# Expert stage of a one-core transformer block: three y banks, one bank for the dots, another order of VectorE and ScalarE in each half step

## The chip, the cores and the metric

The kernel runs on one core of a Trainium2 chip. The metric is the device time of one execution in microseconds (us). The engines of the core work in parallel and meet only through semaphores: TensorE (PE; its weight loads are shown as PEld), VectorE (DVE), ScalarE (ACT), GpSimd (POOL) and SyncE (SP), which issues most of the transfers. TensorE writes only to the accumulation memory, of which this stage uses eight banks of 128 x 512 float32.

## What is computed

One layer on 1024 tokens of width 1024: a mixer of three kinds of attention, then a feed-forward layer in which each token picks experts out of 16384. The change lies in that last part alone:

```python
def peer_block(hb, w_q, keys, u, v):
    """hb (T,D) -> (T,D): sum_h sum_{e in top-k(h)} softmax(score)_e * v_e * gelu(u_e . x)."""
    ...
    g = jax.nn.softmax(best_s, axis=-1)
    act = jax.nn.gelu(jnp.einsum('thkd,td->thk', u[idx], hb, preferred_element_type=F32), approximate=False)
    return jnp.einsum('thk,thkd->td', (g * act).astype(v.dtype), v[idx])
```

## The kernel before

The mixer, the projections, the routing (which token picks which expert with what gate) and the building of a dense gate matrix come first and take 1790 us of the profiled execution. Then `experts` runs, which is what the change touches. It treats the tokens in two ways. The first 512 tokens (`NA` = 4 tiles of 128) take the sparse way: each has 128 picks, GpSimd fetches row after row of v with an indirect transfer into `ring`, ScalarE multiplies a half row by its weight into the bank `prod`, and VectorE adds that to `total` (`add_row`). The other 512 tokens (`TBD`) take the dense way: all 16384 experts in 128 chunks of 128. For chunk n the dots u.x are 24 matmuls into a bank of `dots`; ScalarE applies Gelu there; VectorE multiplies by the gates g (`weigh`); then `whi` (rounded, ScalarE) and `wlo` (the rest, VectorE) are made from the same bank. All operands are split so, into a rounded high and a low part: `uhi`, `ulo`, `vhi`, `vlo`.

A stage s is two chunks, 2s and 2s + 1; there are 64 stages, and each has two half steps c = 0, 1. In a half step TensorE does the dots of chunk 2s + c and then, for the stage before, four of the eight output products of six matmuls each: two that go to y banks, one that is accumulated over all stages in a `held` bank and never taken out, and a third for a y bank. With 24 + 24 matmuls a half step has 48, a stage 96. Six of eight products per stage are so added to `total` by VectorE (`add`). The half step of VectorE holds, before: `low_v` (two operations on halves), `weigh`, the first add, one row add, `low_u` (two), a row add, `wlo`, a row add, the second add, two row adds, the third add, three row adds: seventeen operations, and once per stage the small product `ex_present` that makes the weights of the next rows. In the first two stages another, simpler order is used.

The order on each engine is written out by hand in the functions `stage` and does not change at run time; the first two and the last two stages are written out, the others are a loop of two stages. The waits that matter:

- TensorE may write y bank n % 2 when the add two products back is done (`y_added`), and dots bank c when `wlo` of two chunks back is done.
- ScalarE may write `prod` when the row add two back is done (`row_added`), and rounds v (`vhi`) first in each half step.
- SyncE loads, per half step, u for four chunks ahead when `ulo` frees the buffer, then g for two chunks ahead when `weigh` is done, then v for two chunks ahead when `vlo` is done. At the entry it loads u for chunks 2 and 3, then waits for the stores of the gate matrix, then loads g for chunks 0 and 1.

## Time and profile before

| | us |
|---|---|
| timed, median of 3 | 3216.74 (3216.42 to 3217.35) |
| profiled execution, span | 3492.1 |
| of it, up to the first dots of the expert stage | 1790 |
| of it, expert stage and tail | 1702 |

The timed runs and the profiled one are executions of the same program; the profiled one is recorded instruction by instruction, and only its span is known, 275 us above the timed median. The profile lists for each engine what it executed and when; an idle time in front of an instruction is put down to the engine or transfer whose signal came last. Where that signal has no source in the record it says "remote" or "issue". The ends of matmuls are modelled, their starts are recorded. Lines such as L2142 are those of the kernel before.

### The profile page before, as it was taken

The numbers are of one execution on the slowest core, as the hardware profiler recorded it, in microseconds if no ns is written. First come the engines' busy times: TensorE is split into PE (matmuls) and PEld (weight loads), VectorE is DVE, ScalarE is ACT, GpSimd is POOL, SyncE is SP. The second block draws the span as 40 slices with busy tenths as digits, with TensorE's granted clock in tenths as the row PEclk, the third lists the DMA queues.
The fourth block names the chain that finished last, engine by engine and source line by source line (L and its number), as shares of the span: only waits on it lengthen the run. The fifth ranks groups of instructions, "written<-read, shape, count | busy, mean of one in ns | idle before, by whom it ended". The sixth has DMA issues, their size and how long they took to land.

```text
span 3492.1 us, 49503 instructions
## 1 busy us (share of the span) xinstructions
PE 3192.0 (91%) x14956; PEld 2577.3 (74%) x14956; DVE 2453.1 (70%) x5180; ACT 1676.2 (48%) x2260; POOL 1545.0 (44%) x1329
## 2 busy tenths in 40 slices
PE   6999889979999999999989988898998899889986
PEld 3799556768888878888867777676777677777765
DVE  4631555536888886666638888788887787878878
ACT  2210244323333244444436666666666666666655
POOL 2000335134333233333346666566666666666653
PEclk8999789989999999999999999999999999999998
DMA  5610000223323234544567878787777778778877
GB/s 203 211 52 24 16 25 1 79 86 106 111 88 110 81 116 160 208 163 168 199 228 253 273 257 279 246 273 258 265 262 264 249 264 268 257 263 267 270 246 243
DMA packets 325789, 645.32 MB, mean 185 GB/s; under 512 B 169264, under 2 KB 170688, under 8 KB 322752
## 3 DMA queue, kind: packets, MB, share of 16 engines
q1 hardware_dynamic: 233280, 337.63, 29.0%
q0 software_dynamic: 91264, 272.96, 23.2%
q10 hardware_dynamic: 1152, 33.55, 2.3%
q8 instruction: 51, 0.84, 0.1%
q14 instruction: 42, 0.34, 0.0%
HBM read 568.52 MB, written 75.50 MB: 184 GB/s over the span
## 4 chain that ended last, share of the span: by engine, by line
PE 26%; DVE 14%; issue 12%; another core or an unknown queue 5%; ACT 4%; DVEq 1%; ACTq 0%; DMA 0%; SPq 0%
PE ga_dots L1470 8%; DVE total L2266 6%; PE ex_y L2142 5%; PE ex_dots L2132 4%; PE ga_dots L1474 4%; PE gm_prod L1929 3%; DVE total L2235 3%; ACT ex_vhi L2202 2%; PE ex_dots L2135 2%; DVE px_ulo L1520 2%; DVE ex_wlo L2223 1%; DVE ex_vlo L2223 1%; ACT ex_prod L2183 1%; DVE ex_dots L2246 1%
## 5 line engine op out<-in xcount | busy, mean ns | idle before, releaser
L2183 ACT ACTIVATE ex_prod<-ex_ring,ex_present 128x512 f32<-128x512 f32 x1024 | 693.3, 686 | 542.3 <-DVE total L2266 366.9
L2102 POOL DMA_INDIRECT ex_ring<-peer_v_dram,sp_row x512 | 537.6, 1050 | 472.2 <-ACT ex_prod L2183 345.2
L2266 DVE TENSOR_TENSOR total<-total,ex_prod 128x512 f32<-128x512 f32 x1016 | 671.3, 682 | 22.2 <-ACT ex_prod L2183 11.6
L2097 POOL DMA_INDIRECT ex_pick<-act_scratch,sp_place x512 | 492.7, 962 | 177.0 <-issue 156.2
L1460 POOL TENSOR_TENSOR px_ulo<-px_u,px_uhi 128x1024 fp32r<-128x1024 f32 x128 | 310.2, 2426 | 549.6 <-ACT px_uhi L1454 549.4
L2142 PE MATMUL ex_y<-ex_vhi,ex_whi 128*128 128x512 f32 x768 | 321.2, 418 | 150.0 <-DVE total L2235 134.4
L2132 PE MATMUL ex_dots<-h_hi_b,px_uhi 128*128 128x512 f32 x1024 | 421.2, 411 | 4.2 <-PEq L1887 4.1
L2132 PE MATMUL ex_dots<-h_lo_b,px_uhi 128*128 128x512 f32 x1024 | 417.1, 407 | 0.0
L2235 DVE TENSOR_TENSOR total<-total,ex_y 128x512 f32<-128x512 f32 x378 | 258.2, 683 | 210.6 <-remote 163.9
L1987 DVE TENSOR_SCALAR gm_b_hot<-gm_iota,second_T,gate_T 128x128 f32<-128x128 f32 x512 | 258.5, 575 | 169.3 <-PE gm_prod L1929 166.5
L2142 PE MATMUL ex_y<-ex_vhi,ex_wlo 128*128 128x512 f32 x768 | 313.6, 408 | 6.8 <-issue 6.7
L2142 PEld LDWEIGHTS ex_y<-ex_vhi,ex_whi 128*128 128x128 f32 x768 | 147.8, 192 | 228.8 <-DVE total L2235 176.5
L2142 PE MATMUL ex_y<-ex_vlo,ex_whi 128*128 128x512 f32 x768 | 311.9, 406 | 4.3 <-issue 4.2
L2135 PE MATMUL ex_dots<-h_hi_b,px_ulo 128*128 128x512 f32 x1024 | 255.1, 390 | 5.9 <-issue 5.7
L2132 PEld LDWEIGHTS ex_dots<-h_hi_b,px_uhi 128*128 128x128 f32 x1024 | 207.6, 203 | 52.2 <-issue 5.0
L2132 PEld LDWEIGHTS ex_dots<-h_lo_b,px_uhi 128*128 128x128 f32 x1024 | 205.9, 201 | 46.2
L1470 PE MATMUL ga_dots<-h_hi_a,px_uhi 128*128 128x512 f32 x576 | 229.9, 399 | 0.0
L2135 PEld LDWEIGHTS ex_dots<-h_hi_b,px_ulo 128*128 128x128 f32 x1024 | 192.0, 188 | 46.8 <-issue 7.3
L1470 PE MATMUL ga_dots<-h_lo_a,px_uhi 128*128 128x512 f32 x576 | 224.5, 390 | 0.0
L2223 DVE SCALAR_TENSOR_TENSOR ex_vlo<-ex_vhi,px_v 128x512 fp32r<-128x512 f32 x256 | 165.8, 689 | 35.2 <-ACT ex_vhi L2202 25.9
L2142 PEld LDWEIGHTS ex_y<-ex_vhi,ex_wlo 128*128 128x128 f32 x768 | 150.7, 196 | 42.3 <-issue 9.7
L1520 DVE SCALAR_TENSOR_TENSOR px_ulo<-px_uhi,px_u 128x512 fp32r<-128x512 f32 x256 | 164.9, 686 | 18.5 <-ACT px_uhi L1515 18.5
(299 smaller groups left out, 6450.4 us busy)
## 6 DMA issues: line engine op xcount, KB each, us to landing
px_u<-peer_u_dram SPq DMA_DIRECT2D x256, 512.0 KB, 3.6
px_v<-peer_v_dram SPq DMA_DIRECT2D x128, 512.0 KB
gate_scratch<-gm_out ACTq DMA_DIRECT2D x8, 4096.0 KB, 11.9
ex_g<-gate_scratch SPq DMA_DIRECT2D x128, 256.0 KB
act_scratch<-ga_act SPq DMA_DIRECT2D x72, 256.0 KB, 2.1
w_in_raw<-w_ada_dram SPq DMA_DIRECT2D x64, 256.0 KB, 4.1
act_scratch<-ra_act SPq DMA_DIRECT2D x56, 256.0 KB, 2.2
w_ada_half<-w_ada_dram SPq DMA_DIRECT2D x4, 2048.0 KB, 14.0
```

Of the source, the lines that this page charges most:

```text
L1460: eng.tensor_tensor(self.ulo[:, c], self.u[:, c], self.uhi[:, c].bitcast(F32), ALU.subtract).then_inc(self.ulo_ready, 1)
L1470: self.nc.tensor.matmul(self.ps[:, c], self.uhi[:, c, kk], b[:, kk], start=kk == 0 and b is self.hi, stop=False)
L1987: last = nc.vector.tensor_scalar(b_hot[:, g % 2, t], iota[:], second_T[:, token], gate_T[:, token], ALU.is_equal, ALU.mult)
L2097: nc.gpsimd.indirect_dma_start(weights[:, i:i + 1], None, places, bass.IndirectOffsetOnAxis(ap=picks[:, i:i + 1], axis=0)).then_inc(pick_i ...
L2102: nc.gpsimd.indirect_dma_start(ring[:, i], None, rows, bass.IndirectOffsetOnAxis(ap=which[:, RING * s + i:RING * s + i + 1], axis=0)).then ...
L2132: nc.tensor.matmul(dots[:, c], uhi[:, c, kk], b[:, kk], start=kk == 0 and b is hi, stop=False)
L2135: mm = nc.tensor.matmul(dots[:, c], ulo[:, c, kk], hi[:, kk], start=False, stop=kk == KD - 1)
L2142: mm = nc.tensor.matmul(dst, w[:, b, c, t * P:(t + 1) * P], x[:, b, c, half * HALF:(half + 1) * HALF], start=opens and c == 0 and w is whi ...
L2183: nc.scalar.activation(prod[:, h], ring[:, i, h * HALF:(h + 1) * HALF], ACT.Copy, scale=present[:, b, i:i + 1]).then_inc(prod_ready, 1)
L2223: return nc.vector.scalar_tensor_tensor(dst, high.bitcast(F32), -1.0, full, ALU.mult, ALU.add)
L2235: nc.vector.tensor_tensor(dst, dst, y[:, n % 2], ALU.add).then_inc(y_added, 1)
L2266: nc.vector.tensor_tensor(total[:, t, at], total[:, t, at], prod[:, h], ALU.add).then_inc(row_added, 1)
```

## The change

In `experts`: the y products rotate over three banks instead of two, and the dots have one bank instead of two, so that the number of banks stays eight. TensorE therefore waits before dots(n) for `wlo` of chunk n - 1, and before a y product for the add three products back. The third add of a half step is executed in the half step after it (`sums(2)` in c = 1, `carried` in c = 0 of the next stage); as the first one of these has nothing to add to, a memset of that part of `total` stands in its place. The order of the operations in a half step changes on ScalarE and VectorE: Gelu and `weigh` come first, `wlo` before `ulo`, and v is rounded after the fourth row product (ScalarE) and the fifth row add (VectorE). The special order of the first two stages is gone. On SyncE g is loaded as soon as `weigh` is done, then u, then v; at the entry the wait for the stores and the two loads of g come ahead of the loads of u for chunks 2 and 3.

```diff
@@ experts
+    YB = 3
-        dots = ps("ex_dots", [P, 2, TBD])
+        dots = ps("ex_dots", [P, TBD])
-        y = ps("ex_y", [P, 2, HALF])
+        y = ps("ex_y", [P, YB, HALF])
@@ SyncE
+                stream.stores_done(sp)
+                for c in range(2):
+                    load_g(c, c)
                 for c in range(2):
                     sp.wait_ge(stream.ulo_ready, c + 1)
                     stream.load_u(sp, 2 + c, c)
-                stream.stores_done(sp)
-                for c in range(2):
-                    load_g(c, c)
...
                         n = 2 * s + c
+                        if not last or n + 2 < CH:
+                            sp.wait_ge(weighted, n + 1)
+                            load_g(n + 2, c)
                         if not last:
                             sp.wait_ge(ulo_ready, n + 3)
                             stream.load_u(sp, n + 4, c)
                         if not last or n + 2 < CH:
-                            sp.wait_ge(weighted, n + 1)
-                            load_g(n + 2, c)
                             sp.wait_ge(vlo_ready, n + 1)
                             stream.load_v(sp, n + 2, c)
@@ TensorE
                     if not first:
-                        pe.wait_ge(wlo_ready, n - 1)
+                        pe.wait_ge(wlo_ready, n)
...
                             product(held[:, part], b, part, opens, closes).then_inc(held_ready, 1)
-                            pe.wait_ge(y_added, ADDED * s + n - 1)
-                        elif not opens or n >= 2:
-                            pe.wait_ge(y_added, ADDED * s + n - 1)
-                        product(y[:, n % 2], b, HELD + n, True, True).then_inc(y_ready, 1)
+                        if not opens or n >= YB:
+                            pe.wait_ge(y_added, ADDED * s + n + 1 - YB)
+                        product(y[:, n % YB], b, HELD + n, True, True).then_inc(y_ready, 1)
@@ ScalarE
+                        act.wait_ge(dots_ready, n + 1)
+                        nc.scalar.activation(dots[:], dots[:], ACT.Gelu).then_inc(gelu_ready, 1)
+                        products(c, 0, 1)
+                        act.wait_ge(weighted, n + 1)
+                        nc.scalar.activation(whi[:, b, c], dots[:], ACT.Copy).then_inc(whi_ready, 1)
+                        products(c, 1, 2)
+                        if not last or n + 2 < CH:
+                            split_u(n + 2, c, s + 1)
+                        products(c, 2, 4)
                         act.wait_ge(v_in[c], 16 * s + 16)
                         if not first:
                             act.wait_ge(y_ready, ADDED * s - ADDED)
                         nc.scalar.activation(vhi[:, b, c], v[:, c], ACT.Copy).then_inc(vhi_ready, 1)
...
+                        products(c, 4, 8)
@@ VectorE
+                def carried(s, b, first):
+                    if not first:
+                        add(s - 2, b, ADDED - 1, False)
+                    elif b:
+                        nc.vector.memset(total[:, NT - 1, HALF:], 0.0).then_inc(cleared, 1)
+                        dve.wait_ge(cleared, 1)
...
+                        weigh(s, c)
+                        if c:
+                            sums(2)
+                        else:
+                            carried(s, b, first)
+                        rows(c, 0, 1)
+                        low_weights(s, b, c)
+                        rows(c, 1, 2)
+                        sums(3 * c)
+                        if not last or n + 2 < CH:
+                            low_u(n + 2, c)
+                        rows(c, 2, 4)
+                        sums(3 * c + 1)
+                        rows(c, 4, 5)
                         if not first:
                             dve.wait_ge(y_ready, ADDED * s - ADDED)
                         low_v(s, b, c)
...
                         rows(c, 5, 8)
...
                     add_row(ST - 1, j, False)
+                    if j == 0:
+                        carried(ST, 0, False)
```

VectorE, one half step near the end of the stage (`ex_vlo` is the rounding rest of v, `ex_dots<-ex_g` is `weigh`, `total<-total,ex_y` an add from a y bank, `total<-total,ex_prod` a row add). Before:

```order
L2255 TENSOR_TENSOR ex_present<-ex_pick,sp_gate 128x8
L2223 SCALAR_TENSOR_TENSOR ex_vlo<-ex_vhi,px_v 128x512 x2
L2246 SCALAR_TENSOR_TENSOR ex_dots<-ex_g,ex_dots 128x512
L2235 TENSOR_TENSOR total<-total,ex_y 128x512
L2266 TENSOR_TENSOR total<-total,ex_prod 128x512
L1520 SCALAR_TENSOR_TENSOR px_ulo<-px_uhi,px_u 128x512 x2
L2266 TENSOR_TENSOR total<-total,ex_prod 128x512
L2223 SCALAR_TENSOR_TENSOR ex_wlo<-ex_whi,ex_dots 128x512
L2266 TENSOR_TENSOR total<-total,ex_prod 128x512
L2235 TENSOR_TENSOR total<-total,ex_y 128x512
L2266 TENSOR_TENSOR total<-total,ex_prod 128x512 x2
L2235 TENSOR_TENSOR total<-total,ex_y 128x512
```

Changed:

```order
L2262 TENSOR_TENSOR ex_present<-ex_pick,sp_gate 128x8
L2253 SCALAR_TENSOR_TENSOR ex_dots<-ex_g,ex_dots 128x512
L2235 TENSOR_TENSOR total<-total,ex_y 128x512
L2273 TENSOR_TENSOR total<-total,ex_prod 128x512
L2223 SCALAR_TENSOR_TENSOR ex_wlo<-ex_whi,ex_dots 128x512
L2273 TENSOR_TENSOR total<-total,ex_prod 128x512
L2235 TENSOR_TENSOR total<-total,ex_y 128x512
L1520 SCALAR_TENSOR_TENSOR px_ulo<-px_uhi,px_u 128x512 x2
L2273 TENSOR_TENSOR total<-total,ex_prod 128x512 x2
L2235 TENSOR_TENSOR total<-total,ex_y 128x512
L2273 TENSOR_TENSOR total<-total,ex_prod 128x512
L2223 SCALAR_TENSOR_TENSOR ex_vlo<-ex_vhi,px_v 128x512 x2
```

The rounding of v has moved from ahead of `weigh` to behind the fifth row add, `wlo` from behind `ulo` to ahead of it, and the first add is now that of the half step before.

ScalarE at the entry of the stage, where there are no output products yet (`px_uhi` and `ex_vhi` are the rounded u and v, `ex_dots<-ex_dots` is Gelu). Before:

```order
L1515 ACTIVATE px_uhi<-px_u 128x1024
L2202 ACTIVATE ex_vhi<-px_v 128x1024
L2204 ACTIVATE ex_dots<-ex_dots 128x512
L1515 ACTIVATE px_uhi<-px_u 128x1024
L2212 ACTIVATE ex_whi<-ex_dots 128x512
L2202 ACTIVATE ex_vhi<-px_v 128x1024
L2204 ACTIVATE ex_dots<-ex_dots 128x512
```

Changed:

```order
L1515 ACTIVATE px_uhi<-px_u 128x1024
L2201 ACTIVATE ex_dots<-ex_dots 128x512
L2204 ACTIVATE ex_whi<-ex_dots 128x512
L1515 ACTIVATE px_uhi<-px_u 128x1024
L2212 ACTIVATE ex_vhi<-px_v 128x1024
L2201 ACTIVATE ex_dots<-ex_dots 128x512
```

Gelu and `whi` of chunk 0 stand ahead of both roundings.

SyncE at the same place. Before:

```order
L1887 UNCONDITIONAL_BRANCH
L2057 UNCONDITIONAL_BRANCH
L1506 DMA px_u<-peer_u_dram 128x1024 x2
L2064 DMA ex_g<-gate_scratch 128x8x64 x2
L1506 DMA px_u<-peer_u_dram 128x1024
```

Changed:

```order
L1887 UNCONDITIONAL_BRANCH
L2058 UNCONDITIONAL_BRANCH
L2065 DMA ex_g<-gate_scratch 128x8x64 x2
L1506 DMA px_u<-peer_u_dram 128x1024 x2
L2065 DMA ex_g<-gate_scratch 128x8x64
```

The two gate loads stand ahead of the two loads of u.

## Rows read from the trace of the kernel before

**Rows 1.** Head of the page and TensorE's share.

```profile
span 3492.1 us, 49503 instructions
PE 3192.0 (91%) x14956; PEld 2577.3 (74%) x14956; DVE 2453.1 (70%) x5180; ACT 1676.2 (48%) x2260; POOL 1545.0 (44%) x1329
```

**Rows 2.** Engines by stretch: us, busy (x) of each, PEclk, DMA share, GB/s.

```profile
0.00:1790.00 1790.00, 1687.60 (x8812) 1387.89 (x8812) 1089.66 (x2925) 624.75 (x725) 514.67 (x305) 0.96 0.32 112
1790.00:3474.00 1684.00, 1504.40 (x6144) 1189.43 (x6144) 1348.58 (x2242) 1051.50 (x1535) 1030.34 (x1024) 0.96 0.79 262
```

**Rows 3.** Waits in the expert stretch: who for whom, us in total, times, longest.

```profile
PEld ex_y L2142 <- DVE total L2235: 176.5, 100, 5.2
DVE total L2235 <- remote: 163.9, 51, 5.0
...
ACT ex_dots L2204 <- remote: 51.9, 18, 4.5
```

**Rows 4.** TensorE by time: start, us, instruction, [idle before, releaser].

```profile
2215.54 0.53 PE L2142 MATMUL ex_y<-ex_vhi,ex_whi 128*128 128x512 f32 x1 [3.96 <-DVE total L2235]
...
2216.30 0.63 PE L2142 MATMUL ex_y<-ex_vhi,ex_wlo 128*128 128x512 f32 x1
...
2224.06 0.39 PE L2142 MATMUL ex_y<-ex_vhi,ex_whi 128*128 128x512 f32 x1
...
2234.94 0.39 PE L2142 MATMUL ex_y<-ex_vhi,ex_whi 128*128 128x512 f32 x1
...
2241.64 0.50 PE L2142 MATMUL ex_y<-ex_vhi,ex_whi 128*128 128x512 f32 x1 [1.81 <-DVE total L2235]
```

**Rows 5.** A product's last matmul, and VectorE's add of that product, by time.

```profile
2208.48 0.39 PE L2142 MATMUL ex_y<-ex_vhi,ex_wlo 128*128 128x512 f32 x1
...
2214.80 0.69 DVE L2235 TENSOR_TENSOR total<-total,ex_y 128x512 f32<-128x512 f32 x1 [4.22 <-remote]
```

**Rows 6.** VectorE by time: two undisturbed half steps.

```profile
2548.75 1.30 DVE L2223 SCALAR_TENSOR_TENSOR ex_vlo<-ex_vhi,px_v 128x512 fp32r<-128x512 f32 x2 [0.21 <-ACT ex_vhi L2202]
2549.96 0.69 DVE L2246 SCALAR_TENSOR_TENSOR ex_dots<-ex_g,ex_dots 128x512 f32<-128x512 f32 x1
...
2553.56 0.68 DVE L2223 SCALAR_TENSOR_TENSOR ex_wlo<-ex_whi,ex_dots 128x512 fp32r<-128x512 f32 x1
...
2558.59 0.69 DVE L2266 TENSOR_TENSOR total<-total,ex_prod 128x512 f32<-128x512 f32 x1 [0.16 <-issue]
2559.57 1.29 DVE L2223 SCALAR_TENSOR_TENSOR ex_vlo<-ex_vhi,px_v 128x512 fp32r<-128x512 f32 x2 [0.29 <-ACT ex_vhi L2202]
...
3423.53 1.29 DVE L2223 SCALAR_TENSOR_TENSOR ex_vlo<-ex_vhi,px_v 128x512 fp32r<-128x512 f32 x2 [0.36 <-ACT ex_vhi L2202]
...
3434.50 1.32 DVE L2223 SCALAR_TENSOR_TENSOR ex_vlo<-ex_vhi,px_v 128x512 fp32r<-128x512 f32 x2 [0.29 <-ACT ex_vhi L2202]
```

**Rows 7.** ScalarE by time: Gelu and `whi` of one half step.

```profile
2224.26 0.58 ACT L2204 ACTIVATE ex_dots<-ex_dots 128x512 f32<-128x512 f32 x1 [0.47 <-issue]
...
2226.93 0.59 ACT L2212 ACTIVATE ex_whi<-ex_dots 128x512 fp32r<-128x512 f32 x1
```

**Rows 8.** Entry of the expert stage: SyncE, TensorE and VectorE by time.

```profile
1795.53 1.64 SPq L2064 DMA_DIRECT2D ex_g<-gate_scratch  x2
...
1798.41 0.39 PE L2132 MATMUL ex_dots<-h_hi_b,px_uhi 128*128 128x512 f32 x1
...
1804.14 0.47 PE L2132 MATMUL ex_dots<-h_hi_b,px_uhi 128*128 128x512 f32 x1
...
1820.60 0.79 PE L2142 MATMUL ex_y<-ex_vhi,ex_whi 128*128 128x512 f32 x1 [6.70 <-DVE total L2233]
...
1801.51 0.70 DVE L2246 SCALAR_TENSOR_TENSOR ex_dots<-ex_g,ex_dots 128x512 f32<-128x512 f32 x1 [2.28 <-DMA ex_g<-gate_scratch]
...
1811.89 0.17 DVE L2255 TENSOR_TENSOR ex_present<-ex_pick,sp_gate 128x8 f32<-128x8 f32 x1 [4.18 <-issue]
```

**Rows 9.** Tail: the last dots of TensorE, VectorE's first operation after the rows.

```profile
3443.72 1.98 PE L2135 MATMUL ex_dots<-h_hi_b,px_ulo 128*128 128x512 f32 x8
...
3469.72 1.22 DVE L2319 TENSOR_TENSOR total<-total,gate 128x1024 f32<-128x1024 f32 x1
```

More of the change, by code:

```diff
@@ L2128, in dot_products @@
                     if not first:
-                        pe.wait_ge(wlo_ready, n - 1)
+                        pe.wait_ge(wlo_ready, n)
                     for kk in range(KD):
                         for b in (hi, lo):
-                            nc.tensor.matmul(dots[:, c], uhi[:, c, kk], b[:, kk], start=kk == 0 and b is hi, stop=False)
+                            nc.tensor.matmul(dots[:], uhi[:, c, kk], b[:, kk], start=kk == 0 and b is hi, stop=False)
                     pe.wait_ge(ulo_ready, n + 1)
                     for kk in range(KD):
-                        mm = nc.tensor.matmul(dots[:, c], ulo[:, c, kk], hi[:, kk], start=False, stop=kk == KD - 1)
+                        mm = nc.tensor.matmul(dots[:], ulo[:, c, kk], hi[:, kk], start=False, stop=kk == KD - 1)
                     mm.then_inc(dots_ready, 1)
@@ L2202, in stage @@
                         nc.scalar.activation(vhi[:, b, c], v[:, c], ACT.Copy).then_inc(vhi_ready, 1)
-                        act.wait_ge(dots_ready, n + 1)
-                        nc.scalar.activation(dots[:, c], dots[:, c], ACT.Gelu).then_inc(gelu_ready, 1)
-                        if not first:
-                            products(c, 0, 1)
-                        if not last or n + 2 < CH:
-                            split_u(n + 2, c, s + 1)
-                        if not first:
-                            products(c, 1, 2)
-                        act.wait_ge(weighted, n + 1)
-                        nc.scalar.activation(whi[:, b, c], dots[:, c], ACT.Copy).then_inc(whi_ready, 1)
-                        products(c, 0 if first else 2, 8)
+                        products(c, 4, 8)
                 run(act, stage)
@@ L2227, in low_u, with add @@
                     stream.low_u(dve, n, c)
-                def add(s, n, first):
+                def add(s, b, n, first):
                     dst = total[:, NA + (HELD + n) // 2, n % 2 * HALF:(n % 2 + 1) * HALF]
@@ L2245, in weigh @@
                     dve.wait_ge(gelu_ready, 2 * s + c + 1)
-                    nc.vector.scalar_tensor_tensor(dots[:, c], g[:, c], 1.0, dots[:, c], ALU.mult, ALU.mult).then_inc(weighted, 1)
+                    nc.vector.scalar_tensor_tensor(dots[:], g[:, c], 1.0, dots[:], ALU.mult, ALU.mult).then_inc(weighted, 1)
                 def low_weights(s, b, c):
                     dve.wait_ge(whi_ready, 2 * s + c + 1)
-                    low_part(wlo[:, b, c], whi[:, b, c], dots[:, c]).then_inc(wlo_ready, 1)
+                    low_part(wlo[:, b, c], whi[:, b, c], dots[:]).then_inc(wlo_ready, 1)
                 def weigh_picks(s, b, turn):
@@ L2280, in sums @@
                         if not opening:
-                            add(s - 1, n, first)
+                            add(s - 1, 1 - b, n, first)
                     for c in range(2):
                         n = 2 * s + c
+                        weigh(s, c)
[12 more added lines that the diff above has]
+                        rows(c, 4, 5)
                         if not first:
@@ L2287, in stage @@
                         low_v(s, b, c)
-                        if first:
-                            weigh(s, c)
-                            sums(3 * c)
-                            low_u(n + 2, c)
-                            low_weights(s, b, c)
-                            sums(3 * c + 1)
-                            sums(3 * c + 2)
-                            rows(c, 0, 8)
-                            continue
-                        weigh(s, c)
-                        sums(3 * c)
-                        rows(c, 0, 1)
-                        if not last or n + 2 < CH:
-                            low_u(n + 2, c)
-                        rows(c, 1, 2)
-                        low_weights(s, b, c)
-                        rows(c, 2, 3)
-                        sums(3 * c + 1)
-                        rows(c, 3, 5)
-                        sums(3 * c + 2)
                         rows(c, 5, 8)
@@ L2312, in finish @@
                 def finish(t):
-                    if t in range(NA, NA + HELD // 2):
+                    if 0 <= 2 * (t - NA) < HELD:
                         for half in range(2):
-                            at = slice(half * HALF, (half + 1) * HALF)
-                            last = nc.vector.tensor_tensor(total[:, t, at], held[:, 2 * (t - NA) + half],
-                                                           k.gate2[:, at], ALU.mult)
+                            at, group = slice(half * HALF, (half + 1) * HALF), 2 * (t - NA) + half
+                            source = held[:, group] if group < HELD else total[:, t, at]
+                            last = nc.vector.tensor_tensor(total[:, t, at], source, k.gate2[:, at], ALU.mult)
                     else:
@@ L2327, in _ @@
                     add_row(ST - 1, j, False)
+                    if j == 0:
+                        carried(ST, 0, False)
                     if j % 2 and j // 2 < ADDED:
-                        add(ST - 1, j // 2, False)
+                        add(ST - 1, 1, j // 2, False)
                 dve.wait_ge(row_added, 2 * PICKS)
```

8 lines of the change are left out of this document (4 added, 4 removed).

## The prediction

> **What bounds the kernel now.** I read the table of engine time by stretch first, then the waits, then TensorE and VectorE instruction by instruction. Everything that changes lies in the expert stretch, 1790 to 3474 us of the profiled execution [rows 2]: 6144 matmuls, 96 for each of the 64 stages. What one half step of a stage costs TensorE when nobody stops it is the distance between two of its first output products, 2224.06 and 2234.94: 10.88 us for 48 matmuls, 0.2267 us each [rows 4]. At that pace the 6144 take 1393 us, but from 1790.10 to the last one near 3466 they take 1676. So the profiled execution loses 283 us here.
>
> Where? The waits name VectorE's adds out of the y banks as the largest cause for TensorE (176.5 us at the weight loads), and, on VectorE's side, a releaser that the profile can't name (163.9 us; ScalarE has 51.9 of the same kind) [rows 3]. Seen closely, the unnamed waits are signals of TensorE that arrive late: the first product of a half step issues its last matmul at 2208.48 (0.39 us), VectorE waits for it from 2210.58, and starts the add only at 2214.80, 5.9 us after the product's end. TensorE, out of banks, stands for 3.96 us until then [rows 4, 5]. There is about one such event per stage. One half step later VectorE is behind and TensorE waits 1.81 us for the third bank use [rows 4].
>
> Now the choice on which all depends. The timed runs have a median of 3216.74 us and the profiled span is 3492.1 [rows 1]: 275 us less. The stage's loss is 283 us. From 1790 to 3474 a run without any loss in the loop would take 1393, plus 3 for entry (the third group of dots starts 14.0 us after 1790.1 where 48 matmuls are 10.9), plus 8 at the tail (VectorE adds until 3469.7, 24.0 us after the last dots end at 3445.7, where TensorE has 72 matmuls or 16.3 us left), plus 4.3 to 3474: 1408 us [rows 4, 8, 9]. The timed run, if its other parts take what they take here, has 1684 - 275 = 1409. So I take it that the late signals belong to the profiled execution and are hardly there in a timed one, and that the timed stage is within 1 us plus X of TensorE's floor, where X is what the recording costs in the first 1790 us. I can't read X; TensorE's busy share there, 94% [rows 2], leaves little room, and I bound it by 0 and 30 us.
>
> **The change part by part, for a timed run.**
>
> VectorE's own cycle. Undisturbed, from one rounding of v to the next, it takes 10.82 us (2548.75 to 2559.57), and with the small product for the next rows 10.97 (3423.53 to 3434.50) [rows 6]: 21.79 per stage against TensorE's 21.76. Both are full; that is the real state of the stage. Of the 10.82, seventeen operations at a 0.60 pitch are 10.2; the rest is a wait for the last row product (0.16 idle) and one for ScalarE's v (0.29), each some 0.1 more in pitch. Rounding v late moves ScalarE's work ahead of three row products, so the second wait (0.37) goes, and VectorE's half step is 10.45. What is late next is TensorE at 10.88. Worth: 64 x (21.79 - 21.76) = 2 us, with nothing more to take because TensorE is the floor. The slack of 0.4 us per half step is worth more only where something disturbs.
>
> Three y banks and the third add half a step later. A product now waits for the add three products back. The third add moves to just after the next `weigh`, 1.4 us after the dots' end, and its bank is needed 4.1 us after that end (three products of 1.36). Before, that use of a bank met the first add of the same half step at 2.4: slack 1.7 before, 2.0 now. In a timed run without waits both are nothing; the cover is the dot products.
>
> One bank for dots. TensorE may start dots(n+1) only when `wlo` of n is done: Gelu 0.43 after the last matmul's start, then 0.58, `weigh` 0.69, `whi` 0.59, `wlo` 0.68, and some 0.2 between them: 3.0 us after the dots [rows 4, 6, 7]. In the loop four products (5.44 us) lie between two groups of dots, so this is covered, with 2.4 us left. In the first stage there are no products: dots(1) and dots(2) each wait about 3.0 where before they started at 1798.41 and 1804.14 with no gap to speak of [rows 8]. That is +6.0. A gap of that size can drop the granted clock: after the 3.96 us gap matmuls last 0.63 instead of 0.39 and issue 0.43 apart for about eight of them [rows 4]; about half of such gaps do this, so +1.5 for two.
>
> Gate loads first. Before, they are issued at 1795.53 and the first `weigh`, at 1801.51, waited 2.28 us for them [rows 8]. They can't go earlier, since both kernels wait for the stores of the gates; but the two loads of u no longer stand ahead of them. This keeps the 3.0 above from becoming 5; u for chunk 2, issued about 7 us later than before, is needed only at 1810. Net 0, bounds -2 and +2. In the loop the three loads of a half step go out at three times instead of two, all with 17 to 21 us until use: nothing waits for DMA in the loop, and I price it at 0.
>
> Before's own entry. TensorE waited 6.70 us at 1820.60 for the first add, which stood behind the wait for the first row weights (VectorE at 1811.89) [rows 8]. Of that some 2 to 5 us may be real in a timed run. In the new order the dots come later and the row products are spread, so they are gone; but by the balance above before can hold at most 1 + X there.
>
> Tail. Rounding v of the last chunk and one carried add now come after the last dots: three operations more on VectorE, +1.8; TensorE waits longer for `vlo` there, beside VectorE's longer chain [rows 9].
>
> Sum: +6.0 + 1.5 + 1.8 = +9.3, less what before loses in a timed run and the new order recovers. That lies between 0 and 1 + X, at most 31; the rows nearest to it are the 2 us of the full VectorE and the 2 to 5 us of the entry, and I take 8. Net +1: **3218 us**.
>
> A rule of the Trainium skill bears on this (Perfetto Trace Analysis, section Identifying the Most-Contended Engine): matmul busy time is a poor measure of how near TensorE is to its limit, weight load busy time a good one. In the expert stretch weight loads are busy for 1189 of 1684 us, 71% [rows 2]. By that rule alone there would be 29% to gain, nearly 500 us. The rows say less: a load takes 1189 / 6144 = 0.194 us of a pitch of 0.2267, so 85% is full here, and a timed run, with the same loads in 1409 us, would stand at 84%.
>
> **Rivals.**
>
> A, faster: part of the late signals, or of the waits behind them, is in timed runs too (X is 15 to 30). For it: the waits are regular and large. Against: the balance leaves room only if the front is inflated. The spare bank and VectorE's slack then take back most: 9 - 25 = -16, some 3200 us; with the whole of X 3192.
>
> B, slower: the single dots bank decides. The chain from dots to `wlo` has 2.4 us of cover, and ScalarE now has a row product ahead of `whi`, which needs its gathered row and VectorE's last add. Where VectorE is later than 2.4 us at `weigh`, TensorE stands at the dots, and nothing after it catches up since TensorE is the floor. In a timed run this happens rarely: the entry's 9.3 us in full and some 3 us in the loop, recovered nothing: 3228 us. It decides once before's recoverable loss is under 3 us.
>
> C: the loads. The DMA engines are busy 79% at 1684 us [rows 2]; the same work in 1409 us is 94%. If they are the true bound of the timed stage, neither order matters: the edges alone, +0 to +9, 3221 us. I count it with the forecast.
>
> **How the numbers follow.** A measurement of this kernel tells about 0.2% (6.4 us) from no change. Forecast with C, within that: 0.43. A: 0.33, faster. B: 0.24, slower. The range runs from A's far end to a little beyond B: 3192 to 3230, leaving out larger gains (0.1) and a dots wait in many half steps (0.1).
>
> **What would show it.** In the profile after: the 1.81 us waits of TensorE at y gone; VectorE's rounding of v without its 0.29 wait; TensorE idle about 3 us before the second and third group of dots; VectorE some 26 us instead of 24.0 from the last dots to the last row. The profiled span itself should fall by far more than the timed median, perhaps 100 us, since there the spare bank meets late signals: that alone would prove the step that sets the two apart. I am wrong if the timed median falls by over 20 us, or if TensorE waits for `wlo` all through the loop.

## The result, and the profile after

The changed kernel takes 3228.33 us (median of 7 executions, 3228.03 to 3231.54) beside 3217.35 us for the kernel before (7 executions, 3213.74 to 3222.28): ratio 1.0035, 95% interval 1.0025 to 1.0044. That is 11 us more: slower, by more than the 0.2% that the prediction takes for no change. When it was timed again the ratio was 1.0033 (1.0022 to 1.0045), 8 us more by the medians. The ratios here are not the quotients of the two medians; the interval belongs to the ratio, and where the two differ I go by the ratio. The forecast was 3218 us with a range of 3192 to 3230; the time lies in the range, at the place of rival B.

The head of the page after, where [rows 1] had 3492.1 us and a TensorE of 91%:

```profile
span 3226.2 us, 49506 instructions
PE 3085.5 (96%) x14956; PEld 2544.3 (79%) x14956; DVE 2441.5 (76%) x5181; ACT 1677.2 (52%) x2260; POOL 1592.7 (49%) x1329
```

The recorded span fell by 266 us while the timed median rose by 11. So the two recordings must not be set against each other. The kernel before was therefore recorded two more times, and here is its head from the second recording (its times below):

```profile
span 3220.9 us, 49503 instructions
PE 3086.2 (96%) x14956; PEld 2542.4 (79%) x14956; DVE 2448.1 (76%) x5180; ACT 1674.0 (52%) x2260; POOL 1545.5 (48%) x1329
```

These are two alike kernels. From here "before" means this second recording unless [rows] are named.

Engines in the expert stretch by the table of windows (us, busy and count of PE, PEld, DVE, ACT, POOL, then granted clock, DMA share, GB/s), as in [rows 2]. After:

```profile
1790.00:3210.00 1420.00, 1399.87 (x6143) 1157.17 (x6141) 1339.78 (x2245) 1051.49 (x1534) 1077.96 (x1024) 0.99 0.93 311
```

Before, second recording:

```profile
1790.00:3210.00 1420.00, 1398.23 (x6144) 1154.45 (x6144) 1350.98 (x2249) 1049.19 (x1535) 1031.62 (x1024) 0.99 0.92 312
```

TensorE is busy for all but 20 of 1420 us in both, the granted clock is 0.99 (the 2.4 GHz level), and the DMA engines stand at 92 to 93%, as the forecast had it for a loop without losses (94%).

The loop after, by time (start, us, engine, line, operation, [idle before, releaser]). TensorE's last eight matmuls of the dots in two half steps running, then VectorE between them:

```profile
2208.18 1.98 PE L2137 MATMUL ex_dots<-h_hi_b,px_ulo 128*128 128x512 f32 x8
...
2219.06 1.98 PE L2137 MATMUL ex_dots<-h_hi_b,px_ulo 128*128 128x512 f32 x8
```

```profile
2207.12 1.29 DVE L2223 SCALAR_TENSOR_TENSOR ex_vlo<-ex_vhi,px_v 128x512 fp32r<-128x512 f32 x2
...
2209.77 0.69 DVE L2273 TENSOR_TENSOR total<-total,ex_prod 128x512 f32<-128x512 f32 x1 [0.16 <-ACT ex_prod L2184]
2210.37 0.16 DVE L2262 TENSOR_TENSOR ex_present<-ex_pick,sp_gate 128x8 f32 x1
2210.81 0.70 DVE L2253 SCALAR_TENSOR_TENSOR ex_dots<-ex_g,ex_dots 128x512 f32<-128x512 f32 x1 [0.28 <-ACT ex_dots L2201]
2211.41 0.68 DVE L2235 TENSOR_TENSOR total<-total,ex_y 128x512 f32<-128x512 f32 x1
...
2212.61 0.68 DVE L2223 SCALAR_TENSOR_TENSOR ex_wlo<-ex_whi,ex_dots 128x512 fp32r<-128x512 f32 x1
...
2218.00 1.29 DVE L2223 SCALAR_TENSOR_TENSOR ex_vlo<-ex_vhi,px_v 128x512 fp32r<-128x512 f32 x2
```

The half step is 10.88 us, TensorE's floor of [rows 4]. Every one from the fourth on is 10.88, and no wait of TensorE stands in them. The rounding of v (`ex_vlo`) has no wait ahead of it any more; VectorE now waits for Gelu instead (0.28, in the next half step 0.36), which is its slack showing. `wlo` is done at 2213.29; the next dots start at 2215.4 (16 matmuls ahead of 2219.06), so the single bank has 2.1 us of cover. The carried add is done at 2212.09; its bank is wanted three products after the dots' end at 2210.0, at 2214.1: slack 2.0.

The same two engines before, second recording:

```profile
2204.76 1.98 PE L2135 MATMUL ex_dots<-h_hi_b,px_ulo 128*128 128x512 f32 x8
...
2215.64 1.98 PE L2135 MATMUL ex_dots<-h_hi_b,px_ulo 128*128 128x512 f32 x8
```

```profile
2206.33 1.30 DVE L2223 SCALAR_TENSOR_TENSOR ex_vlo<-ex_vhi,px_v 128x512 fp32r<-128x512 f32 x2 [0.16 <-ACT ex_vhi L2202]
...
2217.14 1.29 DVE L2223 SCALAR_TENSOR_TENSOR ex_vlo<-ex_vhi,px_v 128x512 fp32r<-128x512 f32 x2 [0.29 <-ACT ex_vhi L2202]
```

10.88 us here too, with VectorE's 10.81. The late signals of [rows 3] and [rows 5] are gone, and with them the 3.96 and 1.81 us waits of [rows 4]. There was nothing in the loop to win.

What differs is the two edges. The entry after, by time; [rows 8] has the same place before:

```profile
1788.94 0.77 PE L2134 MATMUL ex_dots<-h_hi_b,px_uhi 128*128 128x512 f32 x1 [4.10 <-PEq L1887]
...
1799.91 0.77 PE L2134 MATMUL ex_dots<-h_hi_b,px_uhi 128*128 128x512 f32 x1 [3.89 <-DVE ex_wlo L2223]
...
1811.17 0.47 PE L2134 MATMUL ex_dots<-h_hi_b,px_uhi 128*128 128x512 f32 x1 [2.91 <-DVE ex_wlo L2223]
...
1823.76 0.39 PE L2134 MATMUL ex_dots<-h_hi_b,px_uhi 128*128 128x512 f32 x1
...
1797.72 0.70 DVE L2253 SCALAR_TENSOR_TENSOR ex_dots<-ex_g,ex_dots 128x512 f32<-128x512 f32 x1 [6.42 <-DMA ex_g<-gate_scratch]
```

Before, second recording, TensorE:

```profile
1790.42 0.77 PE L2132 MATMUL ex_dots<-h_hi_b,px_uhi 128*128 128x512 f32 x1 [4.12 <-PEq L1887]
...
1815.32 0.50 PE L2142 MATMUL ex_y<-ex_vhi,ex_whi 128*128 128x512 f32 x1 [1.06 <-DVE total L2233]
...
1816.83 0.39 PE L2132 MATMUL ex_dots<-h_hi_b,px_uhi 128*128 128x512 f32 x1
...
1828.99 0.50 PE L2142 MATMUL ex_y<-ex_vhi,ex_whi 128*128 128x512 f32 x1 [2.45 <-DVE total L2233]
1830.50 0.39 PE L2132 MATMUL ex_dots<-h_hi_b,px_uhi 128*128 128x512 f32 x1
...
1842.07 0.39 PE L2132 MATMUL ex_dots<-h_hi_b,px_uhi 128*128 128x512 f32 x1
```

From the first dots to the fourth group: 34.82 us after (1788.94 to 1823.76), 26.41 before (1790.42 to 1816.83), +8.4. After, 3.89 and 2.91 are waits for `wlo`, where before has one wait of 1.06 in this stretch: 5.7 more. The other 2.7 is matmuls that issue 0.43 us apart instead of 0.23. Over the three groups they cost 1.6, 2.9 and 1.7 us after, so 4.6 behind the two waits. Before they cost 2.9, 0.2 and 0.4, nearly all in the first group, which in both kernels follows an idle time of 4.1 us. Then before loses in its next two half steps 13.67 + 11.57 - 2 x 10.88 = 3.5 us; after loses none.

The tail after: the last dots, the wait for `vlo` (the profile says "issue"; `vlo` is done at 3186.57 and the weight load starts at 3186.64), VectorE's first operation after the rows (as [rows 9]).

```profile
3176.50 1.98 PE L2137 MATMUL ex_dots<-h_hi_b,px_ulo 128*128 128x512 f32 x8
...
3186.67 0.47 PE L2144 MATMUL ex_y<-ex_vhi,ex_whi 128*128 128x512 f32 x1 [2.76 <-issue]
...
3203.80 1.22 DVE L2320 TENSOR_TENSOR total<-total,gate 128x1024 f32<-128x1024 f32 x1
```

Before, second recording:

```profile
3173.08 1.98 PE L2135 MATMUL ex_dots<-h_hi_b,px_ulo 128*128 128x512 f32 x8
...
3198.56 1.23 DVE L2319 TENSOR_TENSOR total<-total,gate 128x1024 f32<-128x1024 f32 x1
```

27.30 against 25.48 us: +1.8. In the third recording of before it is 26.13, and so +1.2.

To compare recordings I use the expert stage's own length, from the first dots to the span's end, because the part ahead of it, the same code in every kernel here, took from 1783.7 to 1790.4 us from one recording to the next. Before: 3220.9 - 1790.4 = 1430.5. After: 3226.2 - 1788.9 = 1437.3. The difference, 6.8, is 8.4 - 3.5 + 1.8, up to rounding.

### The profile page after: what moved, and what is told of

The parts are those of the page before. It is cut to its first block, busy times and chain, and to the rows that moved or that the text cites. A ratio compares the mean times of both kernels' runs of the same rounds, so it can differ in the third digit from the quotient of the medians.

```text
span 3226.2 us, 49506 instructions
## 1 busy us (share of the span) xinstructions
PE 3085.5 (96%) x14956; PEld 2544.3 (79%) x14956; DVE 2441.5 (76%) x5181; ACT 1677.2 (52%) x2260; POOL 1592.7 (49%) x1329
## 4 chain that ended last, share of the span: by engine, by line
PE 58%; DVE 1%; issue 1%; DMA 0%; ACT 0%; ACTq 0%; DVEq 0%; SPq 0%
PE ex_y L2144 16%; PE ex_dots L2134 14%; PE ga_dots L1470 8%; PE ex_dots L2137 7%; PE ex_held L2144 5%; PE ga_dots L1474 4%; PE gm_prod L1929 4%; DVE total L2273 0%; DMA act_scratch<-ga_act 0%; DVE total L2320 0%; DVE total L2235 0%; DMA ex_g<-gate_scratch 0%; DVE gm_b_hot L1987 0%; ACT ex_prod L2184 0%; DMA gm_iota<-iota_rep_dram 0%
## 5 line engine op out<-in xcount | busy, mean ns | idle before, releaser
L2099 POOL DMA_INDIRECT ex_pick<-act_scratch,sp_place x512 | 540.5, 1056 | 176.4 <-issue 155.8
L2134 PE MATMUL ex_dots<-h_hi_b,px_uhi 128*128 128x512 f32 x1024 | 402.1, 393 | 10.9 <-DVE ex_wlo L2223 6.8
L2134 PE MATMUL ex_dots<-h_lo_b,px_uhi 128*128 128x512 f32 x1024 | 401.5, 392 | 0.0
L2144 PE MATMUL ex_y<-ex_vhi,ex_whi 128*128 128x512 f32 x768 | 299.3, 390 | 2.8 <-issue 2.8
L2144 PE MATMUL ex_y<-ex_vhi,ex_wlo 128*128 128x512 f32 x768 | 299.5, 390 | 0.0
L2144 PE MATMUL ex_y<-ex_vlo,ex_whi 128*128 128x512 f32 x768 | 299.3, 390 | 0.0
L2134 PEld LDWEIGHTS ex_dots<-h_hi_b,px_uhi 128*128 128x128 f32 x1024 | 194.3, 190 | 52.8 <-issue 12.1
L2134 PEld LDWEIGHTS ex_dots<-h_lo_b,px_uhi 128*128 128x128 f32 x1024 | 194.2, 190 | 40.5
L1470 PE MATMUL ra_dots<-h_hi_a,px_uhi 128*128 128x512 f32 x448 | 175.7, 392 | 0.0
L1470 PE MATMUL ra_dots<-h_lo_a,px_uhi 128*128 128x512 f32 x448 | 174.4, 389 | 0.0
```

The lines of the kernel that those rows point to most:

```text
L1470: self.nc.tensor.matmul(self.ps[:, c], self.uhi[:, c, kk], b[:, kk], start=kk == 0 and b is self.hi, stop=False)
L2099: nc.gpsimd.indirect_dma_start(weights[:, i:i + 1], None, places, bass.IndirectOffsetOnAxis(ap=picks[:, i:i + 1], axis=0)).then_inc(pick_i ...
L2134: nc.tensor.matmul(dots[:], uhi[:, c, kk], b[:, kk], start=kk == 0 and b is hi, stop=False)
L2144: mm = nc.tensor.matmul(dst, w[:, b, c, t * P:(t + 1) * P], x[:, b, c, half * HALF:(half + 1) * HALF], start=opens and c == 0 and w is whi ...
```

## The experiments

No experiment leaves out any of the computation.

### First set: the recording, and the parts one by one

The kernel before again, unchanged.

> The kernel before, unchanged, recorded and timed once more. Theory 1 (the loop of the kernel before runs at TensorE's floor in timed runs, and the 283 us lost in its recorded execution are an occasional event of that execution): timed ratio 1.000 within 0.002; the recorded span may be near 3215 us or near 3492 us, and in a recorded span near 3215 us the half steps are 10.88 us each and VectorE has no unnamed waits of 4 us. Rival (recording always slows this kernel because its two banks leave no slack): span again above 3400 us.

Measured: 3215.89 us, ratio 0.9994 (0.9985 to 1.0004), span 3220.9, all half steps of the loop 10.88, no unnamed wait. It was recorded once more later:

> The kernel before, recorded a third time. If the late signals of the first recording (span 3492.1, TensorE to VectorE signals up to 4.2 us late) belong to the kernel, about every second recording shows them, and the span is well over 3300 us. If they were a rare event of that one execution, the span is 3217 to 3224, the loop's half steps are 10.88 us, and no wait of VectorE is put down to a signal from elsewhere. Nothing is left out.

Measured: 3223.9 us for that one execution, span 3222.1, expert stage 1432.4, the loop again at 10.88, no unnamed wait. At its entry TensorE waits 1.72 us for `wlo` at the third group of dots, and 0.58 and 3.20 at the y products: before's entry is not the same from one execution to the next. So in two of three recordings there are no late signals, and no execution of the kernel before, that first recording apart, took over 3223.9 us. The 3492.1 us were an event of one execution. What made TensorE's signals late in it stays open.

The order of the changed kernel on ScalarE and VectorE with the banks of the kernel before (two for dots, two for y); the third add in its own half step.

```diff
@@ VectorE, one half step
-                        low_v(s, b, c)
                         weigh(s, c)
-                        sums(3 * c)
                         rows(c, 0, 1)
+                        low_weights(s, b, c)
+                        rows(c, 1, 2)
+                        sums(3 * c)
...
                         low_u(n + 2, c)
...
+                        low_v(s, b, c)
                         sums(3 * c + 2)
                         rows(c, 5, 8)
```

> The kernel before with two y banks and two banks for dots, but with the new order on ScalarE and VectorE (v rounded late, low weights ahead of ulo); the third add stays in its own half step, behind the rounding of v. Theory 1: the entry is not longer, since dots have two banks; the first add ends about 3.9 us after the dots and TensorE wants its bank at 4.1, so the loop has nearly no slack there: 3215 to 3235 us, any excess as waits of TensorE at y. Rival (the new order by itself is what gives VectorE slack, the third bank nothing): 3216 us and no waits at y.

Measured: 3246.36 us, ratio 1.0091 (1.0075 to 1.0106). The waits, TensorE's weight loads (who for whom, us in total, times, longest):

```profile
PEld ex_y L2142 <- DVE total L2234: 43.1, 126, 1.5
```

In each of 126 half steps TensorE waits for the first add: the half step is 11.09 us on the mean, 0.21 over the floor, 26 us in all. In the half step around 2210 us that add starts at 2210.36, and the product's load at 2211.09; before it started at 2208.14. With `wlo` and a row add ahead of it, two y banks no longer cover it. The third bank pays for the new order, and in its own half step the third add then needs no carrying either (below, `no_carry`).

The kernel before with one bank for dots, in its own order.

```diff
-        dots = ps("ex_dots", [P, 2, TBD])
+        dots = ps("ex_dots", [P, TBD])
...
-                        pe.wait_ge(wlo_ready, n - 1)
+                        pe.wait_ge(wlo_ready, n)
```

> The kernel before with one bank for dots and nothing else changed. Theory 1: the entry costs about 9 us as in the changed kernel; in the loop the low weights are ready some 5.5 us after the dots where TensorE wants the bank at 5.44, so 0.1 to 0.3 us per half step more: 3240 to 3265 us. Rival (the single bank is harmless outside the entry in either order): 3227 us.

Measured: 3234.57 us, ratio 1.005 (1.0034 to 1.0065), less than I gave it.

```profile
PEld ex_dots L2132 <- issue: 38.9, 126, 5.9
```

The weight loads of the dots stand some 0.2 us in each half step of the loop; VectorE ends `wlo` at 2207.25, the load starts at 2207.36. The half step is 10.94 us on the mean, 7 us in all. Here the single bank is just uncovered, since `wlo` comes ninth in VectorE's order; in the changed kernel it comes fourth, which gives the 2.1 us above. I had overrated how far it would be uncovered. Most of the rest of its 18.7 us is the entry: 38.7 us to the fourth group, 12.3 over before.

The changed kernel, with the dots of chunk 1 alone in the third y bank, which nobody uses until the third y product. TensorE's part of the edit (Gelu, `weigh`, `whi` and `wlo` of that chunk go to the same bank):

```diff
+        spare = y[:, YB - 1]
...
-                        dot_products(2 * s + c, c, first and b == 0 and c == 0)
+                        if first and b == 0:
+                            dot_products(c, c, True, spare if c else dots)
+                        else:
+                            dot_products(2 * s + c, c, False, behind=1 if first and c == 0 else 0)
```

> The changed kernel with the dots of chunk 1 in the third y bank, which nothing uses until the third output product; dots(1) then need not wait, and dots(2) waits only for chunk 0's low weights. Theory 1 (the 11 us are the entry, 9.9, and the tail, 1.3): TensorE's waits of 3.89 and 2.91 us at the second and third dots go, with the slow matmuls behind them; 3219 us, 9 us under the changed kernel, within 0.1% of before. Rival (the new order costs in the loop, or the loads at the entry bind): 3226 to 3229 us.

Measured: 3219.82 us, ratio 1.0000 (0.9991 to 1.0009). TensorE's only wait for the dots is now

```profile
1802.25 0.50 PE L2136 MATMUL ex_dots<-h_hi_b,px_uhi 128*128 128x512 f32 x1 [0.26 <-ACT px_uhi L1515]
```

and the fourth group starts 26.0 us after the first (34.8 after). One wait is new, 1.77 us for `vlo` at the first product (1809.78), and is within these 26.0. The stage takes 1429.0 us, 8 less than the changed kernel's. So the greater part of what the changed kernel loses sits in the two waits at the entry; the tail, 27.3 us, is as long as before the edit.

### Second set: the loads, the carried add, the tail

The changed kernel again.

> The changed kernel, unchanged, once more. Recorded so far: from the first dots to the end 1437.3 us against 1430.5 in the second recording of before, 6.8 us, while the medians lie 11.0 apart; the part ahead of the first dots, which is the same code, took 1783.7 to 1790.4 us in six recordings. Theory 1 (the change costs 6.8 us, the other 4 are the varying front part): the front is shorter in some runs here too, times spread over 3222 to 3230 us as those of before spread over 3212 to 3223, ratio near 1.002 to 1.003. Rival (the whole 11 us belong to the change): all runs at 3228 us or more.

Measured: 3224.38 us (3221.7 to 3228.8), ratio 1.0033 (1.0022 to 1.0045). The stage is 1436.8 us (1437.3 in the first recording), the front 1784.9 instead of 1788.9. The two waits are 3.01 and 2.91 us, the tail 27.28. What is particular to the change is steady within 1 us; what varies is the front.

The gate loads behind the loads of u again, as before.

> The changed kernel with the loads at the entry in the order of before: u for chunks 2 and 3, then the wait for the stores, then g. The gates of chunk 0 then land about 4 us later, as before (VectorE's first weigh at 11.4 us after the first dots against 8.8), and with one bank dots(1) waits for it: from first dots to the end 1440 to 1441 us, 3 to 4 more than in the changed kernel. Rival (the order of the loads is worth nothing, as I priced it): 1437 us.

Measured: 3227.8 us, ratio 1.0037 (1.0024 to 1.0051). TensorE at the second group of dots:

```profile
1803.15 0.76 PE L2134 MATMUL ex_dots<-h_hi_b,px_uhi 128*128 128x512 f32 x1 [5.13 <-DVE ex_wlo L2223]
```

5.13 against 3.89 and, in the second recording, 3.01. The stage takes 1439.9 us: issuing the gate loads first is worth some 3 us of it. The timed ratios alone would not have told that, their intervals overlap.

The third add in its own half step, in three banks.

```diff
                         weigh(s, c)
-                        if c:
-                            sums(2)
-                        else:
-                            carried(s, b, first)
...
                         low_v(s, b, c)
+                        sums(3 * c + 2)
                         rows(c, 5, 8)
```

> The changed kernel with three y banks, but the third add in its own half step, behind the rounding of v, as in the run with the order alone. If the third bank by itself removes the wait at y that cost that run 0.21 us per half step, all half steps are 10.88 us and the tail is 0.6 us shorter: from first dots to the end 1436 to 1437 us. Rival (the carried add is needed): TensorE waits at y again, above 1445 us.

Measured: 3223.52 us, ratio 1.0027 (1.0016 to 1.0039); stage 1436.4 against 1436.8, no wait of TensorE in the loop. Carrying the add into the next half step is worth nothing in an undisturbed run.

The mended entry of `after_entry`, and two things for the tail (parts of the edit; `SHARED` are the output tiles 1, 3 and 5): the last v is rounded ahead of its half step's `weigh`, and GpSimd does three of the eight last adds.

```diff
+                for t in SHARED:
+                    pool.wait_ge(gated, t + 1)
+                    pool.wait_ge(x1_in[t], 16)
+                    nc.gpsimd.tensor_tensor(total[:, t], total[:, t], ring[:, t], ALU.add).then_inc(shared_ready, 1)
...
+                        early = last and n == CH - 1
+                        if early:
+                            dve.wait_ge(y_ready, ADDED * s - ADDED)
+                            low_v(s, b, c)
```

> The changed kernel with the dots of chunk 1 in the third y bank; v of the last chunk rounded ahead of its weigh, where VectorE is idle 1.4 us; and the additions of x1 for output tiles 1, 3 and 5 on GpSimd, which is idle at the end. From 1429.0 us (first dots to the end, first of these edits alone) less 1.2 for v and 3.6 for three additions of 1.2 us each: 1424 us, and a time about 6 us under before, ratio 0.998. Rival (GpSimd's additions slow VectorE's beside them, or are the last to end): 1427 to 1430 us, ratio 1.000.

Measured: 3218.63 us, ratio 1.0005 (0.9996 to 1.0014); the stage 1429.7, no gain over 1429.0. GpSimd's add and VectorE's beside it:

```profile
3197.57 3.25 POOL L2134 TENSOR_TENSOR total<-total,ex_ring 128x1024 f32<-128x1024 f32 x1 [16.14 <-DVE total L2350]
```

```profile
3195.12 1.23 DVE L2356 TENSOR_TENSOR total<-total,ex_ring 128x1024 f32<-128x1024 f32 x1
3196.27 2.35 DVE L2350 TENSOR_TENSOR total<-total,gate 128x1024 f32<-128x1024 f32 x2
3198.65 3.24 DVE L2356 TENSOR_TENSOR total<-total,ex_ring 128x1024 f32<-128x1024 f32 x1
```

The same add takes VectorE 1.23 us alone and 3.24 beside GpSimd. They don't overlap, they take turns: GpSimd's add starts at 3197.57 beside VectorE's second gate product, which ends at 3198.62, and ends 2.2 us after it, at 3200.82; VectorE's add starts at 3198.65 and ends at 3201.89, 1.07 us after GpSimd's. In the second of the three pairs GpSimd starts beside two products of VectorE out of the `held` banks (3202.95 to 3204.22), which have one input on the SBUF side and not two; neither is held up, and GpSimd's add takes 2.34:

```profile
3203.11 2.34 POOL L2134 TENSOR_TENSOR total<-total,ex_ring 128x1024 f32<-128x1024 f32 x1 [2.30 <-DVE total L2350]
3204.26 2.27 DVE L2356 TENSOR_TENSOR total<-total,ex_ring 128x1024 f32<-128x1024 f32 x1
```

VectorE's add ends 1.09 us after GpSimd's. The Trainium skill (SBUF — State Buffer, section SBUF: two separate sides) has the rule: VectorE with two SBUF inputs and a GpSimd operation that reads SBUF share one port pair, whoever starts first holds it for the whole instruction, and the other waits. The trace agrees, within 0.2 us: GpSimd's add needs 2.2 us behind VectorE's product where it takes 2.34 unhindered, and VectorE's 1.07 and 1.09 behind GpSimd's where it takes 1.23 alone. From the first gate product to the end there are 23.7 us instead of 22.4: handing out three adds cost 1.3 us. The early v gave back 1.1: 26.2 us from the last eight matmuls of the dots to that product, 27.3 in the changed kernel.

### Third set: what is left when the failed part is taken out

`after_entry` with the early v of `combined` and the add in its own half step, as in `no_carry`; GpSimd has no adds.

> The changed kernel with three differences: chunk 1's dots in the third y bank (as in after_entry), the third add in its own half step (as in no_carry), and the last v rounded ahead of its half step's weighting (as in combined, without GpSimd's adds). Nothing of the computation is left out. Theory 1 (the change costs its edges alone, and the parts add up): from the first dots to the span's end after_entry took 1429.0 us; the early v took 1.1 off in combined, where the rows ended 26.7 us after the last dots began against 27.8 in after_again, and no_carry was 0.4 shorter than after_again. So 1429.0 - 1.1 - 0.4 = 1427.5 us, 3 under the kernel before's 1430.5: 3214.5 beside a kernel before of 3217, ratio 0.999 (0.998 to 1.000). Theory 2 (the third add in its own half step has three y banks and no slack, and the mended entry leaves the first half steps late): half steps over 10.88 in the loop, ratio 1.000 to 1.003. The finish should be back at 19.3 us from 20.6.

Measured: 3213.9 us (3212.66 to 3219.11) beside 3215.39, ratio 0.9995 (0.9986 to 1.0004); span 3210.8, the stage 1427.1 us where 1427.5 was expected, and the finish, from the first gate product to the end, is back at 22.4 (the expectation's 19.3 and 20.6 differ by the same 1.3). The tail to that product is 25.9 us, within before's 25.5 to 26.1. By its recording the stage is 3 to 5 us shorter than before's and 10 shorter than the changed kernel's; by the timed ratio it can't be told from before.

| kernel | timed ratio | expert stage, us | to the fourth dots, us | mean half step of the loop, us |
|---|---|---|---|---|
| before, 2nd and 3rd recording (ratio of the 2nd) | 0.9994 | 1430.5, 1432.4 | 26.4, 26.1 | 10.88 |
| after, twice | 1.0035, 1.0033 | 1437.3, 1436.8 | 34.8, 34.4 | 10.88 |
| order_only | 1.0091 | 1456.2 | 27.5 | 11.09 |
| one_dots | 1.0050 | 1449.2 | 38.7 | 10.94 |
| after_entry | 1.0000 | 1429.0 | 26.0 | 10.88 |
| u_first | 1.0037 | 1439.9 | 37.5 | 10.88 |
| no_carry | 1.0027 | 1436.4 | 34.4 | 10.88 |
| combined | 1.0005 | 1429.7 | 26.0 | 10.88 |
| refined | 0.9995 | 1427.1 | 25.8 | 10.88 |

## Why the prediction was right, and where it was not

**The loss of 283 us belongs to the recording.** Right, and it is what kept the forecast near the time. The balance of [rows 1, 2] against the timed median put the timed stage within 1 us + X of TensorE's floor; the later recordings show the loop at 10.88 in every half step. X, what the recording costs in the front, was bounded by 0 and 30. It is at the low end: the front took 1790.1 in that recording, 1790.4 and 1789.7 in the next two, and over all twelve recordings it goes down to 1783.7, so X is between 0 and 6. The sign named for this step, a recorded span that falls by far more than the timed median (perhaps 100 us), came (266 us), but it proves less than I claimed: the kernel before, recorded again, falls as far. That the spare bank would still meet late signals was never tested, since there were none.

**VectorE's cycle.** 10.45 us of work in 10.88: the rounding's wait is gone as forecast. Worth 2 us: wrong, it is 0. The 10.97 us with the small product was a row of the disturbed recording; in the second one it is 10.91 (2217.14 to 2228.05) beside 10.81, together 21.72 in a stage where TensorE takes 21.76.

**Three banks, the carried add, the loads in the loop.** Priced at 0, slack 2.0: both right. What I did not see is that the new order needs the third bank (order_only, +26 us in the loop): the two edits cancel. Carrying the add is not needed for that (no_carry, no wait in the loop).

**One bank for dots.** Bubbles at the entry 2 x 3.0 and 1.5 of slower matmuls, forecast +7.5; measured 5.7 more of waits and 2.7 more of slow matmuls, 8.4. The waits were sized rightly, and before's own wait in that stretch was left out; the slow matmuls were put too low (4.6 us stand behind the two waits in this recording, 3.6 in the second, where the forecast had 1.5). In the loop covered, 2.4 forecast, 2.1 measured.

**Gate loads first.** "Keeps the 3.0 from becoming 5": 3.01 and 3.89 with them first, 5.13 with u first. In one of two recordings `weigh` still waited for the gates (1797.72), and that is the 0.9 over 3.0.

**Tail.** +1.8 forecast; +1.8 against the second recording of before, +1.2 against the third. The two causes named are shown apart: rounding the last v early takes 1.1 us off (combined), not carrying the add 0.4 (no_carry, 26.87 for 27.28).

**Weight loads.** They are busy for 1157 of 1420 us, 81%, in a stretch in which TensorE has hardly a gap. So the reading from the rows, that the share near 85% is full here, holds, with 81 for the 84 that were expected.

**What before loses and the change recovers, 8 us.** This is the term that failed. The sum without it was +9.3; the edges measure 8.4 + 1.8 = 10.2. Against that stand 2 us of VectorE that were 0, and the entry waits of before, which I put at 2 to 5: 3.5 in one recording (1.06 and 2.45 at the y products), 5.2 in the other (14.43 + 12.48 - 21.76). The other 1 to 4 us of the 8 had no row at all: I had taken them from the space that X left open, toward the middle of a bound and not toward the row nearest to it. With 3.5 for 8 the sum is +5.8, as the recordings show (4.4 to 6.8), and the time 3223.

The timed runs say 11.0 and 8.0 by the medians, 11.3 and 10.6 by the ratios, more than the recordings. If in most timed executions before's entry has no wait, the difference is the bare 10.2. That fits: the fastest execution of before was 3212.53, and its span (some 2 us less), without the shortest front seen (1783.7), leaves 1427, which is 1430.5 less the 3.5. It is argued from three numbers, not shown; a timed execution has no trace. One thing is on record beside it: the two undisturbed recordings of before are executions from the slow end of its spread (spans of 3220.9 and 3222.1 us, where the other timed ones go from 3210.7 to 3220.5), while the changed kernel's first recording is the shortest of its seven. So the recordings may set a poor entry of before against an ordinary one of after; whether that is the missing part stays open.

**The rivals.** A fell: nothing of the late signals is in timed runs. B named the right side and size (3228), by the entry and not by its 3 us in the loop, which were 0. Its condition, a recoverable loss of before under 3 us, is not met in the recordings (3.5 and 5.2) and holds in timed runs only if the argument above does; so part of the hit is luck. Its own sum, 3216.7 + 9.3 + 3, is 3229, and A's far end, 3216.7 + 9.3 - 31, is 3195 and not 3192; neither slip moves the outcome. C can't be excluded as a second bound at a DMA share of 93%, but no engine waits for a transfer in the loop, and TensorE is busy without a gap. I gave B 0.24 where its condition, read off my own balance (1 us + X, X probably small), was likely.

## What to carry to other kernels

When the engine that bounds a loop has no gap in it, giving the others slack buys nothing here, and the price of the edit is what it does to the first and last turn; write those two sums first, and take off them only what a row shows as lost. A bank moved from one use to another is free where products lie between its uses and the work that frees it comes early enough in the order (2.1 us of cover here, against a wait of 0.2 at every group in one_dots), and costs the whole chain (here 3 us each) in the first turns, where there are none; lending the idle bank to those turns takes that back. Before a large wait in a profile is explained, compare the span with the timed median, and record again if they disagree.

## What the runs showed of the hardware

- One of three recordings of the same kernel had signals of TensorE arriving late, 5.9 us after the product's end in the event of [rows 4, 5], about once a stage, and was 8% longer (3492.1 against 3220.9 us); no timed one was. The cause is open.
- The same code ahead of the expert stage takes 1783.7 to 1790.4 us, from execution to execution, which is two thirds of the 10 us over which the timed executions of the kernel before spread. The granted clock goes along with the length: its timed executions with a span under 3214 us have a mean of 0.974 to 0.976, those over 3219 us 0.971 to 0.973. Which of the two follows from the other was not tested.
- Two engines adding in on-chip memory at the same time: VectorE's 128x1024 float32 add took 3.24 instead of 1.23 us beside GpSimd's of 3.25 (2.34 unhindered), one after the other. Help from GpSimd there cost 1.3 us.
- Behind the 3.89 us gap TensorE's matmuls went 0.43 us apart at once, for 5.6 us (granted clock 0.50, the 1.2 GHz level); behind the 2.91 us gap the first five distances were 0.22 to 0.31, and then seven were 0.43, from 1.3 us after the gap's end (granted clock 0.51). The gap's cost stands behind it, 2.9 and 1.7 us, in matmuls that wait for nothing.
